# 128-column slot tables, an earlier parameter load, a mix tile by column halves, and expert outputs of tile 1 by loads in both layers

## The diff under test

There are four parts. The tables `hot` and the matmuls that load them span 128 slots and not 112. The loads of the second norm's parameters (`ffn_par`) are issued after expert 1's turn and not after the loop over the experts. In layer 0, the last mix tile is computed one column half after the other, and each half is taken, put into the moments and transposed by itself; in layer 1, the moments of a tile's first half are formed before the wait for its second. And tile 1's expert outputs come by loads and GpSimd's adds in layer 1 too.

```diff
-             for l, both in ((0, ((0, 48), (4, 52))), (1, ((48,), (52,))))]
+             for l, both in ((0, ((0, 48), (4, 52))), (1, ((48, 56), (52, 60))))]
...
-            return eng.tensor_tensor(out_[:, es, 0:T], iota_s[:, None, 0:T].to_broadcast([P, n, T]),
-                                     pos[:, t, es, None].to_broadcast([P, n, T]), ALU.is_equal)
+            return eng.tensor_tensor(out_[:, es, :], iota_s[:, None, :].to_broadcast([P, n, P]),
+                                     pos[:, t, es, None].to_broadcast([P, n, P]), ALU.is_equal)
...
-                    ins = nc.tensor.matmul(ps[0:T, bank, n * e:n * (e + 1)], onehot[:, e, 0:T],
+                    ins = nc.tensor.matmul(ps[:, bank, n * e:n * (e + 1)], onehot[:, e, :],
...
# SyncE, sums(layer): loads of tiles 0 and 1
-                for t in range(2 - layer):
+                for t in range(2):
...
# GpSimd, experts(layer)
-                for t in range(2 - layer, NT):
+                for t in range(2, NT):
                     pool.dma_start(X[:, t, :], y_rows[layer][t * P:(t + 1) * P, :], accum_op=ALU.add) \
                         .then_inc(first_in[t], 16)
-                for t in range(2 - layer, NT):
-                    pool.wait_ge(first_in[t], 16 if t == 1 else 16 * (layer + 1))
+                for t in range(2, NT):
+                    pool.wait_ge(first_in[t], 16 * (layer + 1))
                     pool.dma_start(X[:, t, :], y_rows[layer][S + t * P:S + (t + 1) * P, :], accum_op=ALU.add) \
                         .then_inc(second_in[t], 16)
-                    if layer == 0 and t == 2:
...
+                    if t == 2:
+                        if layer == 0:
+                            wait_lo(pool, V0 + 1)
+                        pool.wait_ge(tile1_in[0], 16 * (layer + 1))
+                        chain.step(nc.gpsimd.tensor_tensor(X[:, 1, :], X[:, 1, :], Y[layer][0][1][:, :], ALU.add))
+                        pool.wait_ge(tile1_in[1], 16 * (layer + 1))
+                        nc.gpsimd.tensor_tensor(X[:, 1, :], X[:, 1, :], Y[layer][1][1][:, :], ALU.add).then_inc(tile1_added, 1)
...
# ScalarE, experts(layer)
                 turn(0)
                 turn(1)
+                params(layer, 1, ffn_par[layer])
                 with act.Fori(0, 6) as i:
                     turn(2, i)
                     turn(3, i)
-                params(layer, 1, ffn_par[layer])
...
# VectorE, mixed(layer, t)
+                def take(cols, src, n):
+                    nc.vector.scalar_tensor_tensor(out=X[:, t, cols], in0=X[:, t, cols], scalar=ALPHA, in1=src,
+                                                   op0=ALU.mult, op1=ALU.add).then_inc(mix_taken, 1)
+                    dve.wait_ge(mix_taken, n)
...
+                elif layer == 0:
+                    dve.wait_ge(mix_ready, NT)
+                    take(slice(0, BANK), ps[:, 0, :], NT)
+                    half_moments(t, 0)
+                    dve.wait_ge(unit_used, gu0(0, 0))
+                    take(slice(BANK, D), ps[:, 1, :], NT + 1)
+                    half_moments(t, 1)
+                    mean_var(t, t)
                 else:
...
+                    half_moments(t, 0)
+                    if t < NT - 1:
+                        dve.wait_ge(mix_ready, NT + t + 1)
+                    else:
+                        dve.wait_ge(unit_used, gu0(1, 0))
+                    take(slice(BANK, D), ps[:, 4 + t, :], NT + t + 2)
+                    half_moments(t, 1)
+                    mean_var(8 + t, t)
...
# TensorE, mix(layer, t) and the turn of tile 3
-                if layer == 0:
+                if layer == 0 and t == NT - 1:
+                    steps = [(k, h, OUT0 + k) for h in range(2) for k in range(KD)]
+                elif layer == 0:
                     steps = [(k, h, OUT0 + k) for k in range(KD) for h in range(2)]
...
+                        if layer == 0 and t == NT - 1:
+                            turn_tile(t, TRB[layer], first_wait=lambda h: pe.wait_ge(mix_taken, NT + h))
+                            return
...
# TensorE, sums_and_overflow(1)
-                    pe.wait_ge(second_in[t], 16 if t == 1 else 16 * 2)
+                    if t == 1:
+                        pe.wait_ge(tile1_added, 2)
+                    else:
+                        pe.wait_ge(second_in[t], 16 * 2)
```

More of the change, by code:

```diff
@@ L631, in from_turn @@
                     wait_rows_out(pool, layer)
-                    pool.wait_ge(tile1_added, 1)
+                    pool.wait_ge(tile1_added, layer + 1)
                     for t in range(NT):
-                        if layer == 0 and t == 1:
+                        if t == 1:
                             continue
-                        pool.wait_ge(first_in[t], 16 if t == 1 else 16 * (layer + 1))
-                        pool.wait_ge(second_in[t], 16 if t == 1 else 16 * (layer + 1))
+                        pool.wait_ge(first_in[t], 16 * (layer + 1))
+                        pool.wait_ge(second_in[t], 16 * (layer + 1))
                     chain.step(nc.gpsimd.memset(y_over[:, :], 0.0))
@@ L1349, in _, with half_moments @@
             conv_tile(7, 0, (29, 30, 31))
+            def half_moments(t, h):
+                chain.post(nc.vector.bn_stats(stats[:, h, :], X[:, t, h * BANK:(h + 1) * BANK]))
             def moments(q, t):
@@ L1381, in mixed @@
             def mixed(layer, t):
[L1383 to L1386, removed]
-                if layer == 0:
+                def take(cols, src, n):
+                    nc.vector.scalar_tensor_tensor(out=X[:, t, cols], in0=X[:, t, cols], scalar=ALPHA, in1=src,
+                                                   op0=ALU.mult, op1=ALU.add).then_inc(mix_taken, 1)
+                    dve.wait_ge(mix_taken, n)
+                if layer == 0 and t < NT - 1:
+                    dve.wait_ge(mix_ready, t + 1)
                     dve.wait_ge(x_in, 16)
                     b = (6, 0)[t % 2]
-                    cols, src = slice(0, D), ps[:, b:b + 2, :].rearrange("p b n -> p (b n)")
-                else:
[L1392 to L1396, removed]
+                    take(slice(0, D), ps[:, b:b + 2, :].rearrange("p b n -> p (b n)"), t + 1)
+                    moments(t, t)
+                elif layer == 0:
[6 more added lines that the diff above has]
+                    mean_var(t, t)
+                else:
+                    half_moments(t, 0)
[6 more added lines that the diff above has]
+                    mean_var(8 + t, t)
             def route(layer, t):
@@ L1826, in mix @@
                         ins.then_inc(unit_used, 1)
+                    elif layer == 0 and t == NT - 1 and m == KD - 1:
+                        ins.then_inc(mix_ready, 1)
                     elif t < NT - 1 and m == len(steps) - 1:
@@ L1831, in mix, with turn_tile @@
                             f()
-            def turn_tile(t, bank, halves=False):
+            def turn_tile(t, bank, halves=False, first_wait=None):
                 for h in range(2):
+                    if first_wait is not None:
+                        first_wait(h)
                     if halves:
@@ L1908, in f @@
                     def f():
-                        pe.wait_ge(mix_taken, NT * layer + t + 1)
+                        if layer == 0 and t == NT - 1:
+                            turn_tile(t, TRB[layer], first_wait=lambda h: pe.wait_ge(mix_taken, NT + h))
+                            return
+                        pe.wait_ge(mix_taken, (NT + 1) * layer + t + 1)
                         turn_tile(t, TRB[layer])
```

## What the kernel has to compute

```python
for i in range(2):
    m = short_conv_mixer(x, ...) if i == 0 else chunked_sgu_mixer(x, ...)
    x = layer_norm(ALPHA * x + m, ln_mix_g[i], ln_mix_b[i])
    f = grouped_moe(x, router_w, router_bias, w_gate[i], w_up[i], w_down[i])
    x = layer_norm(ALPHA * x + f, ln_ffn_g[i], ln_ffn_b[i])

# grouped_moe: sigmoid scores, the group with the best two, its best two experts, gates from their scores
for e in range(16):
    h = silu(x @ w_gate[e]) * (x @ w_up[e])
    y = y + gates[:, e:e+1] * (h @ w_down[e])
```

## The kernel as it stood

| | |
|---|---|
| time, median of 3 runs | 1137.51 us (1137.08 to 1138.81) |
| profiled execution: its own time, span of its trace | 1137.16 us, 1135.5 us |
| TensorE matmul busy (PE) | 1110.4 us, 98% |
| VectorE, ScalarE, GpSimd busy | 830.0, 655.8, 102.9 us |
| chain of waits, by engine | PE 92%, DMA 4%, VectorE 1%, ScalarE 1%, issue 1% |
| granted TensorE clock, whole span | 0.994 |
| granted TensorE clock, 1110 to 1119 us | 0.62 |
| `Y<-y_rows` loads, from issue to landing (median) | 5.4 us |

### Its profile

How to read it: one execution, slowest core, us unless ns; L and a number is a source line. 1 busy time by engine, 2 the same in 40 slices (tenths; PEclk the granted TensorE clock), 3 DMA queues, 4 the chain that set the end, 5 groups by cost and what they waited for, 6 DMA issues and landing times.

```text
span 1135.5 us, 15394 instructions
## 1 busy us (share of the span) xinstructions
PE 1110.4 (98%) x5448; PEld 879.2 (77%) x5448; DVE 830.0 (73%) x1021; ACT 655.8 (58%) x761; POOL 102.9 (9%) x104
## 2 busy tenths in 40 slices
PE   9999999899999999999999999999999999999995
PEld 8888888577777777777888888888767777777773
DVE  4554556899999989989516455436699898898985
ACT  4422323588888887953417332223558888788862
POOL 2000000021111111020000000000002111111113
PEclk9999999999999999999999999999999999999997
DMA  8925421599999999987405222430399999999985
GB/s 319 406 86 212 148 93 61 207 391 385 385 375 394 376 381 385 392 277 275 161 7 186 74 75 93 165 114 38 135 369 368 385 369 384 389 382 392 381 268 144
DMA packets 51752, 295.97 MB, mean 261 GB/s; under 512 B 8932, under 2 KB 9092, under 8 KB 22128
## 3 DMA queue, kind: packets, MB, share of 16 engines
q1 hardware_dynamic: 35520, 250.63, 57.4%
q0 software_dynamic: 9040, 20.91, 6.4%
q10 hardware_dynamic: 7136, 23.71, 5.5%
HBM read 277.07 MB, written 29.62 MB: 270 GB/s over the span
## 4 chain that ended last, share of the span: by engine, by line
PE 92%; DMA 4%; DVE 1%; ACT 1%; issue 1%; SPq 0%; ACTq 0%; DVEq 0%; POOLq 0%
PE ps L481 27%; PE ps L483 27%; PE ps L482 27%; PE ps L2023 2%; PE ps L1940 2%; DMA raw<-in_w_dense 2%; DMA X<-y_rows 1%; PE ps L2161 1%; PE ps L1850 1%; PE ps L1965 1%; PE ps L1868 1%; PE ps L2063 1%; PE ps L1839 1%; DMA y_rows<-y,odx 1%; PE ps L1891 1%
## 5 line engine op out<-in xcount | busy, mean ns | idle before, releaser
L477 DVE TENSOR_TENSOR lo<-raw,hi 128x1024 fp32r<-128x1024 f32 x320 | 377.5, 1219 | 89.7 <-ACT hi L466 88.3
L466 ACT ACTIVATE hi<-raw 128x1024 fp32r<-128x1024 f32 x320 | 326.9, 1057 | 122.8 <-PE ps L483 88.8
L481 PE MATMUL ps<-hi,xgT_hi 128*112 128x512 f32 x480 | 190.2, 396 | 0.0
L483 PE MATMUL ps<-hi,xgT_lo 128*112 128x512 f32 x480 | 188.8, 393 | 0.0
L482 PE MATMUL ps<-lo,xgT_hi 128*112 128x512 f32 x480 | 187.5, 391 | 0.0
L477 DVE TENSOR_TENSOR lo<-raw_more,hi 128x1024 fp32r<-128x1024 f32 x128 | 154.3, 1222 | 28.2 <-ACT hi L466 24.5
L466 ACT ACTIVATE hi<-raw_more 128x1024 fp32r<-128x1024 f32 x128 | 133.6, 1057 | 50.8 <-DMA raw_more<-in_w_moe 27.1
L481 PE MATMUL ps<-xT_hi,hi 128*128 128x512 f32 x320 | 126.5, 395 | 0.4 <-DVE lo L477 0.4
L482 PE MATMUL ps<-xT_lo,hi 128*128 128x512 f32 x320 | 124.6, 389 | 0.0
L483 PE MATMUL ps<-xT_hi,lo 128*128 128x512 f32 x320 | 124.6, 389 | 0.0
L483 PEld LDWEIGHTS ps<-hi,xgT_lo 128*112 128x112 f32 x480 | 83.8, 175 | 26.0
(11 more groups left out here) (215 smaller groups left out, 1478.3 us busy)
## 6 DMA issues: line engine op xcount, KB each, us to landing
raw<-in_w_moe SPq DMA_DIRECT2D x128, 1024.0 KB, 12.3
raw_more<-in_w_moe SPq DMA_DIRECT2D x64, 1024.0 KB
raw<-in_w_dense SPq DMA_DIRECT2D x39, 1024.0 KB, 4.7
y_rows<-X ACTq DMA_DIRECT2D x4, 2048.0 KB, 24.8
X<-y_rows POOLq DMA_DIRECT2D x10, 512.0 KB, 10.3
x_rows<-X ACTq DMA_DIRECT2D x8, 512.0 KB, 2.6
Y<-y_rows SPq DMA_DIRECT2D x6, 512.0 KB, 5.4
xT_raw<-in_x_t SPq DMA_DIRECT2D x4, 512.0 KB, 6.4
```

Source lines behind the costliest of these rows:

```text
L466: nc.scalar.activation(hi[:, s, :], flat(raw_units(n)), ACT.Copy).then_inc(hi_ready, 1)
L477: eng.tensor_tensor(lo[:, s, :], flat(raw_units(n)), hi[:, s, :], ALU.subtract).then_inc(lo_ready, 1)
L481: nc.tensor.matmul(out_, a_hi, b_hi, start=first, stop=False)
L483: return nc.tensor.matmul(out_, a_lo, b_hi, start=False, stop=last)
```

## On the chip

Change in run time: -0.32%.

The changed kernel took 1132.62 us (median of 6 runs, 1129.28 to 1133.92) beside 1137.18 us of the kernel before in the same runs: a ratio of 0.9968, with a 95% interval of 0.9954 to 0.9982. By the ratio that is 3.6 us less; the two medians stand 4.6 us apart. The forecast was 1128.3 us; the measured median lies 0.1 us above the top of its range. The profiled execution was the fastest of the six (1129.28 us, span 1127.6 us), so its trace shows more gain than the median has.

The account below looks back on a forecast made before the run. The prediction took the tensor engine to set the time, at 92% of the chain of waits. Its terms, 1.1 + 2.5 + 0.3 + 5.3 = 9.2 us saved, gave 1128.3 us, between 1125.3 and 1132.5.

Parts of the forecast that it names:

- the tail: End of layer 1: earlier loads and two GpSimd adds remove TensorE's wait for tile 1; 5.3 us counted of 6.
- The clock: Layer 1's last three tiles: most of the fallen clock goes with the wait; 13.9 us, at full clock 10.8.
- The early parameters: Second norm's parameter loads: their two issues (0.8 us) leave the last scatter's way, 0.3 us in the sum.
- The tables: Table matmuls, eight sets of 16 in the chain: step from 49 ns to about 26; 2.9 us, counted as 2.5.
- The mix by halves: Last mixed tile: half the take, moments and transposes overlap matmuls; about 1.0 us in layer 0, 0.1 in layer 1.
- strongest way to a slower time: Tables cost 1 us, tile 3's accumulate lands 10 us after the adds, tail given back: 1140 us; chance of slower 0.03.

## Review

### Why the forecast was too low

**What happened.** The fourth part, tile 1's expert outputs in layer 1 by loads and GpSimd's adds, made the kernel slower where a gain had been forecast, and took some of what the other parts gave. Put into the kernel before by itself, it cost 0.19%, 2.2 us (ratio 1.0019, interval 1.0010 to 1.0029); undone in the changed kernel, it let the median fall from 1131.70 to 1129.11 us, though these two intervals overlap. The 128-column tables and the mix by column halves, run together without the other parts, gave 0.9961, or 4.4 us; the early parameters added 1.5 us to that (0.9948 with them, with overlapping intervals). 4.4 and 1.5 less 2.2 make 3.7 us, and the changed kernel was measured 3.6 us faster (0.9968), and 3.7 us in a second set of runs. That the sum fits so well is in part luck, as the terms are known to 1 or 2 us.

**The step that failed** is the tail: the forecast let tile 1's loads land some 5 us after their issue, so that two adds of 2.4 us would end as TensorE finished tile 0, and counted 5.3 us of gain. Alone, the part measured a loss of 2.2. The loads were issued when the forecast had said (at 1094.5 us, which is its 1099.3 less the 4.8 by which all had moved up), and the adds were sized right (2.41 and 2.36 us). But the first load took 8.7 us to land and the second 10.0 in one trace, 8.7 and 11.1 in another, where loads of such rows had landed after a median of 5.4 us in the trace before. So the adds ended 2.86 us too late, which is as long as TensorE had waited before for the second accumulate (2.92 us). The DMA engines were full, as the windows view of the changed kernel shows over the time in which the first load was under way (the last two columns are the DMA engines' busy share and GB/s):

```profile
1094.50:1103.30 8.80, 8.80 (x42) 6.79 (x40) 5.03 (x6) 2.57 (x4) 0.86 (x1) 1.00 1.01 256
```

The engines are busy all of the time and move 256 GB/s, where weight loads among the experts move 385 at the same share. The accumulates of tiles 2 and 3 had been issued from 1090.7 us on. An earlier issue only passed the delay on: with the loads issued at 1091.6 and not 1094.5 us, they took 9.0 and 12.3 us, tile 2's first accumulate landed after 10.98 us and not 8.2, and GpSimd, which waits for that accumulate before it adds, ended no sooner. The Trainium skill ("DMA: Bandwidth & Descriptors", section "Issuing engines are not separate DMA queues") says that transfers started by different engines run on the same 16 DMA engines and interleave. The traces agree: GpSimd's accumulate landed 2.8 us later when two more loads of SyncE were issued beside it.

With the rest of the change kept and the accumulates put back, both were in `X` at 1107.0 us and TensorE waited 0.95. The accumulates start as soon as the last scatter has landed, at 1091.0 us there; in the changed kernel the loads started at 1094.5, after VectorE's last split, and needed the two adds after them.

**The clock** was in the forecast as a gain that follows when the wait goes. The wait stayed, and so the clock was left to chance. After waits of 2.92 and 2.71 us (the kernel before; tables and halves alone) the granted clock was 0.50, the lower level, over the next 5 us, and three tiles took 13.9 us. After 3.22 and 2.79 us (the changed kernel's second trace; its loads issued sooner) it was 0.68 and 0.66, the lower level for a part of the stretch, and they took 12.5 and 12.7. After 2.86 us, in the changed kernel's first trace, it was 1.00, and they took 11.0. So a fall cost 1.5 to 2.9 us, and no run shows what decided between these cases. Of the changed kernel's fifteen executions, the two with a mean granted clock of 0.998 were the fastest (1129.28 and 1130.12 us); the eight at 0.994 or 0.995 have a median of 1132.6. 50 small matmuls in the wait held the clock in the trace, and the median was 1.6 us lower, with overlapping intervals.

**The early parameters** were put at 0.3 us; they measure about 1.5 us by the ratios. That term counted only the two issues ahead of the last scaled copy, and these cost nothing in the traces: with the accumulates kept, the last scatter was issued 2.88 us behind the same matmul with the issues in its way (1084.09 after 1081.21 us) and without them (1083.93 after 1081.05). It left out that the parameters' megabyte shared the DMA engines with the last scatter, which landed after 6.5 to 7.1 us in four traces with the early parameters and after 8.0 to 9.1 in three with the late ones. With the accumulates kept, TensorE's wait fell from 2.7 to 0.95 us and the clock held. Whether the gain is as large with loads in the accumulates' place was not run: there the chain goes from VectorE's last split to the loads, and the scatter isn't on it.

**The tables** were put at 2.5 us and gave 3.0 in the trace: 1.49 and 1.48 us in the two layers between the first expert's product and its down product. The step of the table matmuls fell from 49 ns to 25 (0.40 us for 16), as three loads of other 128-column tables had shown. The Trainium skill ("TensorE: Matmul & The Clock Gate", section "Weight-path perf modes — Fast Weight Load (FWL) and DoubleRow") says that a faster weight load switches itself on when there are 128 weights and their type isn't FP32. The trace agrees: 96 ns for a load of 128 bf16 columns, 130 for one of 112 in the same trace. VectorE's larger tables (1.88 us and not 1.67) cost nothing that can be seen.

**The mix by halves** was put at 1.0 us in layer 0 and 0.1 in layer 1; the logits of the last tile came 0.98 us earlier in layer 0 and gained another 0.07 in layer 1. By the first expert's product the gains had grown to 1.32 and 0.56 us, with the shorter matmuls for the first row numbers among it, which the forecast had left out. So the front, which is the stretch up to the first down product of each layer, gave 4.85 us in the trace where 3.6 had been forecast. Some executions lose part of it again among the experts of layer 1, where the weights arrive only just in time: one trace lost 1.65 us there between 967 and 1075 us against another with the same kernel. What share of the spread between executions (1129.28 to 1133.92 us) that makes was not tried.

The forecast's strongest way to a slower time, tile 3's second accumulate landing late behind the adds, had named the right place, the tail, and a wrong link: that accumulate held TensorE in no trace; the wait ahead of tile 1 did.

### What to carry to other kernels

The time from issue to landing of a transfer belongs to the traffic that it was read in; ahead of a change that puts transfers beside others, look at the DMA engines' busy share and GB/s in that stretch, and at what already stands in the queues. A bf16 table that is loaded as weights many times is worth padding to 128 columns, if a trace shows the shorter step for some other load of that kernel. And where parts of a change meet in one stage, run each alone: here one part took back 2 us of what the others gave.

### What the runs showed of the hardware

- A transfer to `X` with an add holds the DMA engines longer for its bytes than a weight load: between 1105 and 1113 us of the trace before, accumulates moved 212 GB/s at a busy share of 1.07, and weight loads between 900 and 1080 us 383 at 0.99.
- GpSimd's add took 3.40 us and not 2.35 in the trace of the fourth part alone, beside a 1.28 us scalar_tensor_tensor of VectorE on two SBUF tiles that had started 0.09 us earlier. In the trace before, a like VectorE instruction took 3.23 us beside a GpSimd add (2.39 us) that had started 0.24 us earlier; it takes 1.28 without one.
- Waits of TensorE of nearly the same length (2.79 and 2.86 us) ended once with the granted clock at its lower level and once with it held.
